# One step of look-ahead for ScalarE's weight conversion, and a place moved from high parts to landed units

### What is the reference?

```python
h = rmsnorm(x, norm_g)
proj = einsum('btd,dc->btc', h, w_in)            # 2048 x 10240
xa, za, v, bg, cg, zb, ga, gb = split(proj)
ya = pool_mixer(xa) * silu(za)                   # trailing means, a small linear map per group
yb = bg * causal_conv3(cg * v) * silu(zb)
merged = sigmoid(ga + b0) * (ya @ w_proj_pool) + sigmoid(gb + b1) * (yb @ w_proj_conv)
x = x + merged @ w_out                           # 2048 x 2048
y = rmsnorm(x, final_norm_g)
```

### What does the change do?

ScalarE converts the units of the next step instead of those of the step after the next. `hi` has three places instead of four, `raw` seven instead of six. VectorE's program already used `units_ahead(s, 1)` and is unchanged.

```diff
-    R_RAW, R_HI, R_LO, R_PS = 6, 4, 4, 4
+    R_RAW, R_HI, R_LO, R_PS = 7, 3, 4, 4
...
             for s in range(NS + 1):
                 after = STEPS[s - 1] if s > 0 else None
                 before = STEPS[s - 2] if s > 1 else None
-                units = units_ahead(s, 2)
+                units = units_ahead(s, 1)
```

### What did one profiled run look like?

One profiled execution on the slowest core, in us unless ns is written; L12 is line 12 of the kernel. 1 busy time (PEld: TensorE's weight loads), 2 busy tenths in 40 slices (PEclk: granted clock), 3 DMA queues, 4 the chain that ended last, 5 costly groups with the idle time before them and its releaser, 6 DMA issues.

```text
span 386.0 us, 8497 instructions; the slowest of 8 cores (383.7 to 386.0 us)
## 1 busy us (share of the span) xinstructions
PE 358.6 (93%) x3644; PEld 351.2 (91%) x3644; DVE 318.7 (83%) x318; ACT 276.4 (72%) x327; POOL 5.6 (1%) x10
## 2 busy tenths in 40 slices
PE   3899889999999999969999999999989999899992
PEld 2799889999999999969999999998989998799992
DVE  2466598989898998799988887889798888999984
ACT  4168568876887687668887777687777768697841
POOL 4000000000000000000000000000000000000000
PEclk9999989999999999989999999999999999999997
DMA  7999999999999999999999999999999999999803
GB/s 200 332 326 340 314 335 343 333 340 336 344 342 321 335 341 317 336 340 342 344 342 338 331 339 324 340 332 335 342 335 334 339 332 312 301 330 325 304 2 115
DMA packets 18469, 121.68 MB, mean 315 GB/s; under 512 B 2304, under 2 KB 2688, under 8 KB 4096
## 3 DMA queue, kind: packets, MB, share of 16 engines
q1 hardware_dynamic: 18432, 121.15, 94.0%
HBM read 119.89 MB, written 1.25 MB: 314 GB/s over the span
## 4 chain that ended last, share of the span: by engine, by line
DMA 44%; PE 28%; DVE 15%; issue 7%; ACT 4%; SPq 1%; DVEq 0%; ACTq 0%
DMA raw<-w_in_dram 40%; PE ps L367 15%; DVE lo L719 10%; PE ps L372 8%; PE ps L361 5%; DMA raw<-w_out_dram 4%; ACT hi L554 1%; ACT low_sum L568 1%; DVE window L757 1%; DVE xg L998 1%; DVE za L729 0%; SPq L320 0%; DVE mixed L825 0%; ACT window L633 0%; PE ps L390 0%
## 5 line engine op out<-in xcount | busy, mean ns | idle before, releaser
L554 ACT ACTIVATE hi<-raw 128x2048 fp32r<-128x2048 f32 x82 | 156.6, 1914 | 59.8 <-DMA raw<-w_in_dram 42.4
L719 DVE TENSOR_TENSOR lo<-raw,hi 128x2048 bf16<-128x2048 f32 x82 | 186.3, 2284 | 4.2 <-ACT hi L554 4.2
L367 PE MATMUL ps<-x_op,hi 128*128 128x272 f32 (+2 forms) x1216 | 164.2, 292 | 0.0
L367 PEld LDWEIGHTS ps<-x_op,hi 128*128 128x128 f32 x1216 | 156.7, 188 | 0.0
L372 PE MATMUL ps<-x_bf,lo 128*128 128x136 bf16 (+2 forms) x1216 | 82.7, 226 | 10.1 <-DVE lo L719 10.1
L372 PEld LDWEIGHTS ps<-x_bf,lo 128*128 128x128 bf16 x1216 | 74.1, 99 | 14.4 <-DVE lo L719 12.0
L367 PE MATMUL ps<-m_op,hi 128*128 128x272 f32 x256 | 34.5, 291 | 1.7 <-DVE m_op L741 1.7
L367 PEld LDWEIGHTS ps<-m_op,hi 128*128 128x128 f32 x256 | 32.6, 188 | 1.9 <-DVE m_op L741 1.9
L719 DVE TENSOR_TENSOR lo<-in_m,hi 128x2048 bf16<-128x2048 f32 x14 | 32.0, 2284 | 2.4 <-ACT hi L554 2.4
L554 ACT ACTIVATE hi<-in_m 128x2048 fp32r<-128x2048 f32 x14 | 26.7, 1911 | 8.1 <-DMA in_m<-w_in_dram 7.3
L554 ACT ACTIVATE hi<-xg 128x2048 fp32r<-128x2048 f32 x12 | 22.9, 1912 | 10.3 <-DMA xg<-w_in_dram 8.7
(11 more groups left out here) (98 smaller groups left out, 217.6 us busy)
## 6 DMA issues: line engine op xcount, KB each, us to landing
raw<-w_in_dram SPq DMA_DIRECT2D x56, 1024.0 KB, 17.0
raw<-w_out_dram SPq DMA_DIRECT2D x16, 1024.0 KB, 11.6
raw<-w_proj_dram SPq DMA_DIRECT2D x14, 1024.0 KB, 14.1
in_m<-w_in_dram SPq DMA_DIRECT2D x13, 1024.0 KB, 19.2
xg<-w_in_dram SPq DMA_DIRECT2D x11, 1024.0 KB, 16.4
x<-x_t_dram SPq DMA_DIRECT2D x4, 304.0 KB, 5.2
raw<-w_mix_dram SPq DMA_DIRECT2D x4, 256.0 KB, 18.8
in_m<-w_proj_dram SPq DMA_DIRECT2D x1, 1024.0 KB, 16.5
```

The lines of the kernel that those rows point to most:

```text
L367: return nc.tensor.matmul(out[:, 0:2 * w].rearrange("p (h n) -> p h n", h=2), hi[:, PART[n] % R_HI, k * P:(k + 1) * P], op, start=first, s ...
L554: nc.scalar.activation(hi[:, n % R_HI, 0:cols], raw(w, 0, cols), ACT.Copy).then_inc(hi_made, 1)
L719: nc.vector.tensor_tensor(lo[:, n % R_LO, 0:cols], raw(w, 0, cols), f32(hi[:, n % R_HI, 0:cols]), ALU.subtract).then_inc(lo_made, 1)
```

### How long did it take before?

| | |
|---|---|
| time, median of 3 runs | 390.07 us |
| time of the profiled execution | 388.31 us |
| span of the profiled execution, slowest core | 386.0 us |
| spans of all 8 cores | 383.7 to 386.0 us |
| busy: TensorE, VectorE, ScalarE | 93%, 83%, 72% |
| DMA, of the span | 121.68 MB, mean 315 GB/s |
| DMA engines busy, 30 to 320 us | 99 to 100% |
| TensorE waiting for a low part (L372), by the view of waits | 10.8 us, 11 times |
| VectorE waiting for ScalarE's copy of a product's low half (L568) in `za` | 11.7 us, 7 times |

### What happened to the run time?

Change in run time: +3.5%.

| | before | after |
|---|---|---|
| time, median | 388.50 us (3 runs, 388.45 to 390.07) | 402.61 us (4 runs, 402.06 to 403.27) |
| span of the profiled execution, slowest core | 386.0 us | 400.3 us |
| spans of all 8 cores | 383.7 to 386.0 us | 398.0 to 400.3 us |
| TensorE busy | 358.6 us | 366.0 us |
| last part of OUT 0 starts on TensorE (median of 8 cores) | 333.7 us | 330.3 us |

The kernel became slower: ratio 1.035, 95% interval 1.032 to 1.039. By the two medians the loss is 14.1 us, by the profiled spans 14.3 us. All comparisons in this document leave out the executions in which some cores were granted a lower clock than the others and the time was far longer; with the one such run of the kernel before, of 418.67 us, its median is 389.28 us.

The account below looks back on a forecast made before the run. It took the body as bounded by nearly full DMA engines, with TensorE close, and OUT by TensorE until a serial ScalarE-VectorE loop exceeds it. 390 + 17.6 (loop) - 3 (body) = 404.6 us, given as 404, range 395 to 411.

Parts of the forecast that it names:

- The limit of the OUT stage: OUT steps: TensorE is the limit, 4.05 + 1.91 = 5.96 us a step, without a gap.
- The loop: OUT steps: one step ahead, each round becomes one serial loop through ScalarE and VectorE, 8.9 us against 5.96, 2.9 us too long.
- The sum of the stage: OUT stage: six rounds convert for OUT 2 to OUT 7, so TensorE ends about 6 x 2.9 = 17.6 us later.
- The base of the sum: Whole kernel: the forecast started from 390 us, in 390 + 17.6 - 3 = 404.6 us.
- The body: Gate and mixer steps: 3 us gained, as units have landed, low-half copies come on time and the DMA queue stays full.
- The moved place: Body: a place more for landed units keeps the DMA queue full; no size of its own, within the 3 us gain.
- The way to the other side: OUT stage: if the conversions form no loop, only the body's gain is left and the kernel takes 386 us.

### Why was the prediction right, and which steps of it missed?

The main cause of the measured loss of 14 us: in the OUT steps, the eight steps of the output projection at the end, the changed kernel chains ScalarE and VectorE into one serial loop, 8.5 us a round, where TensorE needs 5.96 us a step. ScalarE makes the high part of a weight unit (a rounded copy), VectorE the low part (the remainder), and each waits for the other. With nothing changed but ScalarE's order in these steps, the two conversions ahead of the square and the scaling, the changed kernel fell from 410.15 us to 393.6 us on the same chip, 16.6 us less.

- The limit of the OUT stage. The prediction had TensorE as the limit there, 5.96 us a step without a gap. Right: it is so in the kernel before, and it is so again with the loop opened, where the stage takes 42.6 us as before.
- The loop. It said that with one step of look-ahead the round becomes residual, square, scaling, high part, low part, squares added, low part, 8.9 us. Right in kind, and the parts are in the changed kernel's chain. The size was 0.3 us too large: the starts of the residual are 8.56 us apart, since neighbouring instructions of an engine overlap in the trace (the two scalings and the square take 0.93 us from first start to the next conversion, not 1.10 us).
- The sum of the stage, six rounds of 2.9 us, given as 17.6 us (6 x 2.9 is 17.4 us, and the listed parts add up to 8.87 us, which gives 17.5 us). It measured 17.3 us in the two traces (60.0 less 42.7 us of TensorE's time from the last part of the first OUT step to the final sum). That it came so close is luck, as two errors cancelled. The round was smaller than said: 6 x (8.56 - 5.96) would be 15.6 us. But what it has to be set against was smaller too: from the first to the seventh residual the kernel before took 33.8 us, 5.63 us a round, as VectorE came out of the last step before this stage late and was catching up. The prediction saw that VectorE was late there, and counted nothing for the catching up. After, the same stretch took 51.0 us, and 51.0 less 33.8 is 17.2 us.
- The base of the sum. It started from 390 us, 1.6 us above the 388.50 us that the comparison rests on. So the 404.6 us lie 2.0 us above the measured 402.61 us, while the change itself, forecast at 14.6 us, measured 14.1 us.
- The body, all that lies before the OUT steps, 3 us gained. Measured 3.4 us, the median of 8 cores. But the reason given, that with one step less the units "have landed", missed in part. ScalarE still waited 56.7 us for landing units on the slowest core, before 75.1 us, and the median time from issue to landing of the largest group of transfers rose from 17.0 to 23.5 us: by these numbers the added place holds a transfer on its way, not a landed unit. The other half of the reason held, that the copies of the low halves come on time: VectorE's waiting for them, 35.2 us before, is gone, and so is TensorE's waiting for low parts, 10.8 us. VectorE waits for high parts instead, 59.1 us, before 6.5 us, and in the body TensorE waits 4.3 us for them. No run at full clock separates the look-ahead from the added place, so which of the two gave the 3.4 us is not shown.
- That gain is not a property of the change alone. On two other chips, which granted 0.81 of the clock from about 25 to 180 us, TensorE was busy without a gap in that stretch, and the changed body ended 2.9 us later than the one of before on the same chip (339.5 against 336.6 us, medians of 8 cores). There the changed kernel lost 4.9%. The prediction did not foresee this. 2.0 us of it are a wait of TensorE for the low part of an operand (`yb`) at the first step that multiplies the two branches; with the body of before that wait is absent at this clock, with the moved place alone it is 1.7 us. At full clock it is no sign of the change: the kernel before had one of 0.6 to 2.3 us on several cores too.
- The moved place. The prediction did not price it apart. Alone it cost 3.1 us (394.33 against 391.28 us) with two steps of look-ahead. The shorter look-ahead with the old places took 410.2 us, with the new ones 410.15 us on another chip whose kernel before was 0.4 us faster, so with one step of look-ahead the places make no difference that these runs show.
- The way to the other side, 386 us if no such loop formed. It did not come to be. With the loop opened by hand the kernel still took 2.7 us more than before on a chip with the lower clock. For full clock the two traces put it at 402.6 - 17.3 = 385.3 us, an estimate. It has this support: in one execution with the loop opened two cores were granted the full clock, and their spans were 383.1 and 383.0 us, where the same cores had 385.9 and 385.1 us in the kernel before.

How much of the body's 3.4 us is clock? Little. On the slowest core the kernel before was granted 0.89 from 45 to 60 us and 0.83 from 165 to 175 us, stretches in which TensorE also waited, and the changed kernel 1.00 in both. But on cores 0, 1 and 2 the kernel before had 1.00 in the mean from 30 to 60 and from 60 to 330 us, and there the body ended 3.9, 2.3 and 3.4 us earlier all the same.

### What carries over to other kernels?

Look-ahead between two engines is what keeps their round trips apart. When it shrinks, write down for each stage the full round through both engines, in the order of their programs, and set it against the step of the limiting engine: busy shares of 83% and 72% said nothing of a loop 2.6 us longer than the step. Ask it for every stage, as a change may gain where DMA is the limit and lose where the order of the work is. Where the look-ahead has to go, put the work that the other engine waits for ahead of the work that waits for the other engine.

### What did the runs show of the hardware?

- On two of the three chips TensorE was granted 0.81 of its clock from about 25 to about 185 us in every trace, which is neither of its two levels, 1.2 and 2.4 GHz, but between them. 32 matmuls of 128x272 with the same operands took 4.74 us there against 4.25 us at full clock, 11% more. It ended with TensorE still busy: from 185 to 190 us it was granted 1.00 and was busy for 5.00 us. The Trainium skill, "TensorE: Matmul & The Clock Gate", part 1, tells of a third state of 13/16 of the clock, 0.8125, that takes a whole die when three or more of its cores run dense matmuls and holds while the load lasts. The 0.81 agrees. That it holds does not: here it was lifted with the matmuls going on. That it takes the whole die does not either: in one execution with the loop opened, cores 0 and 1 were granted 0.99 in the mean and cores 2 and 3, of the same die, 0.92.
- A wait of TensorE was followed by slower matmuls at times, and at times not. After the wait of 2.41 us before OUT 5, the changed kernel's 32 matmuls took 5.77 us, where those of OUT 4, behind a wait of 2.42 us, took 4.24 us. From 366.5 to 372.5 us the granted clock was 0.72, from 358 to 365 us 1.00. It cost nothing there, as the chain of waits went through ScalarE and VectorE.
- A conversion of 128x2048 took 1.91 us and hardly varied, from 1.89 to 1.92 us. By the Trainium skill, "ScalarE: Activation LUTs", What ACT_TABLE_LOAD costs, an instruction with immediate scale and bias takes 186 ns and 0.833 ns for each element of a row, with 2048 of them an estimate of 1.89 us; the trace agrees.
